# Layer-one mixing: recurrence without division, raw x turned, norm weights as columns, token factors applied late, attention output turned per group

## The diff under test

The norm's per-token factor is no longer put into x before the first product. Raw x is turned, `g_mix` is multiplied in as a column while the turned tile is split, and the factor is applied to what comes out: to the sums of rec, within the rope of q and k, to v, and to the gate sums (on GpSimd). The recurrence's sqrt term is computed as tanh times (1 + a squared) in one VectorE instruction after a ScalarE square, in place of add, reciprocal and multiply; both directions have their own buffers, its steps are placed by tables, and all eight of its weight tiles stay resident. The gate is taken in two halves; out1 runs on the output without its norm factor, which is multiplied in when the product is added to x, and so does out0. Each attention group's output is turned and split as soon as the next group's softmax runs. out0's chunks come in another order. A pair of buffers for small values is shared.

```diff
+OUT0_ORDER = (0, 2, 1, 3, 4, 5, 6, 7)
...
+PAIRS_AT = {2: (0,), 4: (1, 2), 5: (3,), 11: (4, 5), 12: (6, 7)}
+SIGMOIDS_AT = {3: (0,), 5: (1, 2), 6: (3,), 12: (4, 5), 13: (6, 7)}
+TANH_AT = {7: 0, 14: 1}
+EXP_AT = {8: 0, 9: 1, 15: 2, 16: 3}
+RATIO_AT = {9: 0, 10: 1, 16: 2, 17: 3}
+SQRT_AT = {10: 0, 11: 1, 17: 2, 18: 3}
+SCAN_AT = {11: 0, 12: 1, 18: 2, 19: 3}
...
# TensorE
+            def flip_x(f):
+
+                open_bank(side_bank(f), (flip_lo, f + 1))
+                if f == 0:
+                    for b in range(NB):
+                        e.wait_ge(x_in[b], 16)
+                turn(side_bank(f), [x[:, b, t * P:(t + 1) * P] for t in (2 * f, 2 * f + 1) for b in range(NB)]
+                     ).then_inc(flip_mm, 1)
...
             e.wait_ge(ident_in, 16)
-            norm_to_columns(0)
-            side.add(recurrence(), delay=4)
+            for f in range(8):
+                flip_x(f)
+            side.add(recurrence())
             for n in range(LT):
                 stacked_product("rec", n, h, h_groups(0), (conv, n + 1))
+                if n == 0:
+                    factor_on_all(0, (bc_in, 1))
                 side.step()
...
-                if j == 4:
+                if j == 7:
                     side.add(flip_k())
-                if j == 8:
+                if j == 9:
                     side.add(flip_q(0), rate=2)
-                if j == 9:
+                if j == 10:
                     side.add(attention_1(0))
-                    side.add(attention_1(1), delay=4)
+                    side.add(attention_1(1), delay=2)
...
-            open_bank(4, (rs_mean, 1))
-            e.wait_ge(ones_in, 1)
-            e.wait_ge(ylru_sq, 1)
-            for t in range(LT):
-                last = e.matmul(psum[4][:, 0:S], ones[:], h_sum[:, t, :], start=t == 0, stop=t == LT - 1)
-            last.then_inc(ysum_mm, 1)
...
+                if j == 1:
+
+                    open_bank(7, (rs_mean, 2))
+                    e.wait_ge(ylru_sq, 2)
+                    for b in range(NB):
+                        for t in range(LT):
+                            last = e.matmul(psum[7][:, b:b + 1], h_sum[:, t, b * P:(b + 1) * P], ones, start=t == 0, stop=t == LT - 1)
+                    last.then_inc(ysum_mm, 1)
+            for j in OUT0_ORDER:
+                rows_chunk("out0", j, *o_cols, lambda g, b: (ya_lo[b], 2 * g + 2),
+                           lambda n, b: [(x_add, X_ADD["out0"] + 2 * n + b + 1)])
+                side.step()
             side.finish()
-            e.wait_ge(ya_lo[0], 2)
-            for j in range(8):
-                rows_chunk("out0", j, h_hi, h_lo, [(ya_lo[1], 1), (ya_lo[1], 2)],
-                           lambda n, b: [(x_add, X_ADD["out0"] + 2 * n + b + 1)])
...
# ScalarE
+            e.wait_ge(cols_in, 16)
+            for d in range(2):
+                softplus(d)
+            for f in range(8):
+                flip_x(f)
+                if f == 3:
+                    split_to(0)
             e.activation(xn[:, 0, :], x[:, 0, :], ACT.Square, accum_out=first_sums[0]).then_inc(x_sq, 1)
-            norm_to_columns(0)
-            e.wait_ge(const_in, 48)
-            side.add(recurrence(), delay=4)
+            split_to(1)
+            factor_on_all()
+            side.add(recurrence())
...
+            def flip_o(b, g):
+
+                bank = psum[att_bank(b)]
+                e.wait_ge(o_rows[b], g + 1)
+                e.wait_ge(ya_mm[b], g + 1)
+                e.activation(bank[:, 2 * P:4 * P], q_rows[:, b, 256 * g:256 * g + 256], ACT.Square,
+                             accum_out=ya_sums[b][:, g:g + 1]).then_inc(ya_sq[b], 1)
+                if g + b == 0:
+                    e.wait_ge(lru_scan, 4)
+                for i in range(2):
+                    t = 2 * g + i
+                    hi = e.activation(o_cols[0][:, t, b * P:(b + 1) * P], bank[:, i * P:(i + 1) * P], ACT.Copy,
+                                      scale=col("g_attn_out", t))
+                hi.then_inc(ya_hi[b], 1)
...
# VectorE
             def recurrence():
...
-                    e.wait_ge(lru_tanh, r + 1)
-                    e.tensor_scalar(Q[:], T[:], 1.0, None, ALU.add).then_inc(*own.next())
-                    e.wait_ge(dve_step, own.n)
-                    e.reciprocal(Q[:], Q[:]).then_inc(*own.next())
-                    e.wait_ge(dve_step, own.n)
-                    e.tensor_tensor(T[:], T[:], Q[:], ALU.mult).then_inc(lru_ratio, 1)
...
+                    if step in RATIO_AT:
+                        r = RATIO_AT[step]
+                        d = r % 2
+                        e.wait_ge(lru_sq_in, r + 1)
+                        e.scalar_tensor_tensor(out=lru_t[d][:], in0=lru_sq[d][:], scalar=1.0, in1=lru_t[d][:],
+                                               op0=ALU.add, op1=ALU.mult).then_inc(lru_ratio, 1)
...
-            e.wait_ge(lru_scan, 4)
-            e.wait_ge(gelu_in, 1)
-            e.tensor_tensor(ylru[:], gate_c[:], h_sum[:], ALU.mult).then_inc(ylru_in, 1)
-            e.wait_ge(ysum_mm, 1)
-            mean_of(rs_bc[:], psum[4][:, 0:S], LW).then_inc(rs_mean, 1)
-            e.wait_ge(rs_sqrt, 1)
-            e.reciprocal(rs_bc[:], rs_bc[:]).then_inc(*own.next())
...
             for n in range(LT):
                 ahead("gate", n)
-                sum_of_halves(gate_c[:, n, :], "gate", n).then_inc(gate_in, 1)
-                side.step()
...
+                sum_of_halves(gate_c[:, n, :], "gate", n).then_inc(gate_sum, 1)
+                if n == 0:
+                    q_rows_of(1)
+                if n == 5:
+                    lru_rows(0)
+                if n == 7:
+                    lru_columns(0)
+                    lru_rows(1)
+                    lru_columns(1)
+                side.step()
...
# GpSimd
+            for n in range(LT):
+                e.wait_ge(gate_sum, n + 1)
+                e.tensor_tensor(gate_c[:, n, :], gate_c[:, n, :], rec_bc[:], ALU.mult).then_inc(gate_in, 1)
...
# DMA queue
+            e.dma_start(cols[:], A["cols"]).then_inc(cols_in, 16)
+            e.dma_start(ident[:], A["ident"]).then_inc(ident_in, 16)
             for b in range(NB):
                 e.dma_start(x[:, b, :], A["x"][:, b, :]).then_inc(x_in[b], 16)
-            load_gain("g_mix")
-            e.dma_start(ident[:], A["ident"]).then_inc(ident_in, 16)
             load_to(N_RAW - 1)
+            load_lru(0)
```

More of the change, by code:

```diff
@@ L102, in whole @@
         return [(s, j) for s in names for j in range(GEMMS[s].chunks)]
-    out = whole("rec", "qkv", "gate", "out1", "out0", "pq", *EXPERTS, "lat", "kr")
+    out = whole("rec", "qkv", "gate", "out1")
+    out += [("out0", j) for j in OUT0_ORDER]
+    out += whole("pq", *EXPERTS, "lat", "kr")
     out += [("dv", j) for j in range(4)]
@@ L280, in build @@
         rope_t = at("rope_t", o, [P, NB, 2, 64]); o += 4 * NB * 128
-        small = at("small", o, [P, 640]); o += 4 * 640
+        small = at("small", o, [P, 416]); o += 4 * 416
+        rec_bc = at("rec_bc", o, [P, S]); o += 4 * S
         SCR = (o + 63) // 64 * 64
@@ L420, in build @@
             head_cols[name, n, b] = (columns(w), columns(w), columns(w))
+        pick_cols = [head_cols["uq", 2, b][0:2] for b in range(NB)]
         def side_bank(k):
@@ L545, in recurrence @@
             def recurrence():
[L547 to L571, removed]
+                for step in range(LRU_STEPS):
+                    for m in PAIRS_AT.get(step, ()):
+                        d, tiles = pair_tiles(m)
+                        for i, n in enumerate(tiles):
+                            bank = 4 + m % 2 * 2 + i
+                            open_bank(bank, (lru_gate, 2 * m + i + 1))
+                            e.wait_ge(lru_w_in[n // 4], 64)
+                            e.wait_ge(conv, n + 1)
+                            for k in range(2):
+                                last = e.matmul(psum[bank][:, k * S:(k + 1) * S], lru_w[n][:, 2 * d + k, :],
+                                                c_cols[:, n, :], start=True, stop=True)
+                            last.then_inc(lru_mm, 1)
                     yield
@@ L603, in attention @@
                 yield
+                if amid is not None:
+                    amid()
                 yield
@@ L1020, in square_of, with out_squares, flip_x @@
                 return e.activation(waste, x[:, b, QUARTERS[q]], ACT.Square, accum_out=sums[:, q:q + 1])
+            def out_squares(n):
+                for b in range(NB):
+                    e.wait_ge(x_add, X_ADD["out0"] + 2 * n + b + 1)
+                    if n + b:
+                        e.wait_ge(x_sq, 2 * n + b + 1)
+                    square_of(b, n, quarter_sums[0][b], junk_y[:]).then_inc(x_sq, 1)
+            def flip_x(f):
+                e.wait_ge(flip_mm, f + 1)
+                for i in range(2):
+                    t = 2 * f + i
+                    hi = e.activation(h_hi[:, t, :], psum[side_bank(f)][:, i * S:(i + 1) * S], ACT.Copy, scale=col("g_mix", t))
```

(181 more changed lines are left out.)

347 lines of the change are left out of this document (121 added, 226 removed).

## The program it belongs to

```python
h = rms_norm(x, g_mix)
q, k, v, x_gate, x_rec = split(h @ w_in)
y_attn = windowed_gqa_sink(rope(q), rope(k), v, sink)
c = centred_depthwise_conv(x_rec, conv_w, conv_b)
h_rec = rg_lru(c, ..., reverse=False) + rg_lru(c, ..., reverse=True)
y_lru = gelu(x_gate) * h_rec
y = concatenate([rms_norm(y_attn, g_attn_out), rms_norm(y_lru, g_lru_out)])
x = x + y @ w_out
x = x + peer(rms_norm(x, g_ffn), ...)      # then the final norm, and the second layer

def rg_lru(x, w_a, b_a, w_x, b_x, lam, reverse):
    r, i = sigmoid(x @ w_a + b_a), sigmoid(x @ w_x + b_x)      # 64-wide blocks
    log_a = -8 * r * softplus(-lam)
    a, u = exp(log_a), sqrt(-expm1(2 * log_a)) * (i * x)
    return scan(h = a * h + u)                                  # along the tokens
```

## Where the time went without the edit

| what | value |
|---|---|
| time, median of 3 | 3429.76 us (3429.37 to 3433.55) |
| profiled execution's own time / its span | 3426.91 / 3425.1 us |
| TensorE busy | 3303.0 us, 96% of the span |
| VectorE / ScalarE / GpSimd busy | 2102.3 (61%) / 1516.8 (44%) / 189.2 us (6%) |
| mean granted TensorE clock | 0.988 of full |
| TensorE busy in the first three of 40 slices, in tenths | 6, 8, 8 |

### Its profile

One profiled execution on the slowest core, in us unless ns is written; L12 is line 12 of the kernel. 1 busy time (PEld: TensorE's weight loads), 2 busy tenths in 40 slices (PEclk: granted clock), 3 DMA queues, 4 the chain that ended last, 5 costly groups with the idle time before them and its releaser, 6 DMA issues.

```text
span 3425.1 us, 41908 instructions
## 1 busy us (share of the span) xinstructions
PE 3303.0 (96%) x17520; PEld 2824.6 (82%) x17520; DVE 2102.3 (61%) x2532; ACT 1516.8 (44%) x1707; POOL 189.2 (6%) x238
## 2 busy tenths in 40 slices
PE   6888999998999999999999999999999999999999
PEld 5676897877888888888888888778898888888887
DVE  6786589985555555555566666557656666545554
ACT  4554434443444444434343454544544444434442
POOL 0000003760000000000000001000000000000000
PEclk9998999999999999999999999999999999999999
DMA  5433444665556565655556554434455455555554
GB/s 200 160 117 129 160 151 169 188 212 196 217 184 221 183 223 185 218 188 213 192 210 232 192 186 176 172 128 148 172 185 196 173 188 194 195 189 183 187 192 172
DMA packets 103373, 631.68 MB, mean 184 GB/s; under 512 B 9873, under 2 KB 26897, under 8 KB 30609
## 3 DMA queue, kind: packets, MB, share of 16 engines
q1 hardware_dynamic: 103184, 629.00, 51.4%
HBM read 610.08 MB, written 18.87 MB: 184 GB/s over the span
## 4 chain that ended last, share of the span: by engine, by line
PE 90%; DVE 5%; ACT 3%; issue 2%; DMA 1%; POOL 0%; DVEq 0%; SPq 0%; ACTq 0%
PE bank L503 29%; PE bank L504 15%; PE bank L447 14%; PE bank L448 14%; PE bank L449 14%; PE bank L511 1%; PE bank L726 1%; ACT w_hi L971 1%; DVE w_lo L1555 1%; PE bank L616 1%; DVE hot L1963 1%; DVE lru_half L1680 1%; PE bank L555 0%; PE bank L866 0%; POOL small L2323 0%
## 5 line engine op out<-in xcount | busy, mean ns | idle before, releaser
L1555 DVE TENSOR_TENSOR w_lo<-w_raw,w_hi 128x2048 fp32r<-128x2048 f32 (+1 forms) x552 | 1262.9, 2288 | 934.6 <-ACT w_hi L971 934.6
L503 PE MATMUL bank<-h,w_hi 128*128 128x512 f32 x4224 | 1496.6, 399 | 17.3 <-DVE w_lo L1555 15.1
L971 ACT ACTIVATE w_hi<-w_raw 128x2048 fp32r<-128x2048 f32 (+1 forms) x552 | 1053.5, 1909 | 668.5 <-PE bank L449 507.8
L504 PE MATMUL bank<-h,w_lo 128*128 128x256 f32 x4224 | 1186.6, 281 | 0.0
L503 PEld LDWEIGHTS bank<-h,w_hi 128*128 128x128 f32 x4224 | 795.6, 188 | 207.8 <-issue 11.1
L504 PEld LDWEIGHTS bank<-h,w_lo 128*128 128x128 f32 x4224 | 800.7, 190 | 0.4
L447 PE MATMUL bank<-w_hi,hid_e_hi 128*128 128x512 f32 x896 | 348.9, 389 | 0.0
L448 PE MATMUL bank<-w_lo,hid_e_hi 128*128 128x512 f32 x896 | 348.6, 389 | 0.0
L449 PE MATMUL bank<-w_hi,hid_e_lo 128*128 128x512 f32 x896 | 348.6, 389 | 0.0
L447 PE MATMUL bank<-w_hi,h 128*128 128x512 f32 x608 | 244.4, 402 | 14.9 <-DVE w_lo L1555 9.3
L448 PE MATMUL bank<-w_lo,h 128*128 128x512 f32 x608 | 240.1, 395 | 0.0
(11 more groups left out here) (302 smaller groups left out, 3271.9 us busy)
## 6 DMA issues: line engine op xcount, KB each, us to landing
w_raw<-in_u_cols SPq DMA_DIRECT2D x128, 1024.0 KB, 4.8
w_raw<-in_v_rows SPq DMA_DIRECT2D x128, 1024.0 KB, 4.8
w_raw<-in_w_gu SPq DMA_DIRECT2D x88, 1024.0 KB, 4.8
w_raw<-in_w_down SPq DMA_DIRECT2D x44, 1024.0 KB, 4.8
w_raw<-in_w_gate SPq DMA_DIRECT2D x40, 1024.0 KB, 4.8
w_raw<-in_w_dil SPq DMA_DIRECT2D x24, 1024.0 KB, 4.8
w_raw<-in_w_out SPq DMA_DIRECT2D x16, 1024.0 KB, 4.8
w_raw<-in_w_pq SPq DMA_DIRECT2D x16, 1024.0 KB, 4.8
```

What stands on the lines that cost most here:

```text
L503: e.matmul(psum[g.bank[n]][:], hi[:, cut:cut + P], both, start=t == 0, stop=False)
L504: last = e.matmul(psum[g.bank[n]][:, 0:S], lo[:, cut:cut + P], a[:, t, 0, :], start=False, stop=t == g.tiles - 1)
L971: e.activation(w_hi[i % N_SPLIT][:, 0:n], w_raw[i % N_RAW][:, 0:n], ACT.Copy).then_inc(w_hi_in, 1)
L1555: e.tensor_tensor(w_lo[s][:, 0:n], w_raw[i % N_RAW][:, 0:n], w_hi[s][:, 0:n].bitcast(F32), ALU.subtract).then_inc(w_lo_in, 1)
```

## On the chip

Change in run time: -1.5%.

The changed kernel took 3382.29 us (median; 3378.37 to 3384.08) against 3431.66 us for the kernel before: 49.4 us less, a ratio of 0.9853 with a 95% interval of 0.9836 to 0.9870. Its profiled execution spans 3382.1 us, against 3425.1 us.

A forecast was written before the change was run, and what follows sets the result against it. TensorE was taken to bound the whole kernel, but to idle for VectorE and ScalarE chains in the first 400 us. Gains of 46 us less 5 us for new handshakes took 3429.8 to 3389 us, range 3366 to 3412.

The forecast's parts named there:

- That TensorE is held up by VectorE and ScalarE in the first 400 us, and that nothing changes behind: First 400 us: TensorE idles for chains on VectorE and ScalarE, nameable waits 57.8 us; after 400 us nothing changes.
- Divisions and the order of the recurrence: Reciprocals gone, recurrence products placed later: 7 of 9.3 us of split waits and 8 of 10.7 us before those products saved.
- The passage from the gate to out1: Before out1: waits for the gated, squared output (9.6 us) and its split rows (4.9 us) become short, 11 us saved.
- The start: Kernel start: turns need only x, not its norm, and the first split is done half-way through them; 6 us saved.
- Smaller waits: Waits for the attention's norm and for the recurrence's weights: another 8 us saved, by estimate.
- The clock: Fewer gaps keep TensorE's clock up: 6 us on L447's matmuls alone (416 against 389 ns), 6 us counted for all.
- New waits: New handshakes on the path (gelu halves through GpSimd, eight turns of attention output, reordered recurrence): 5 us taken off the gain.
- The strongest way to slower: Eight small attention turns each stall TensorE 4.9 us, 39 us, while half of 46 us comes: 3446 us; slower overall 0.06.

## Review

### Why the prediction was right, and where its terms were off

The prediction was 3389 us, 41 us faster, between 3366 and 3412; the kernel took 3382.3 us, 49.4 us faster. Up to the first product after the mixing ("the mark" below, from one profiled execution of each kernel) 50.3 us are won: TensorE is idle for 37.8 us less and busy for 12.5 us less.

The largest single cause of the gain is the removed division. With the division alone put back into the changed kernel it took 3404.1 us, and 23 of the 49 us were gone, 20.9 by the mark. VectorE serves the recurrence and the split of every weight chunk into high and low parts in one list; each of the four reciprocals of 6.55 us stood ahead of a split there, and with them back the chain that ended last runs over all four, where without them TensorE works through the qkv stage with no idle time. In the old order the removal alone gave 12.4 us, so some 10 of the 23 us come only together with the rest of the change; the intervals leave the size of that difference wide.

The other parts that were tried gave less each. The recurrence's weights kept resident gave 4.6 us in the kernel before. Undone in the changed kernel, the start with raw x cost 4.1 us (5.5 by the mark), and the late factor together with the gate in halves 4.7 us (9.4 by the mark); in the whole time the intervals of these two overlap with the changed kernel's. That is some 36 of 49 us, or 40 of 50 by the mark, a rough sum, since one part was added to the kernel before and the others were taken from the changed one. The rest was not isolated: the new places of the recurrence's steps, the attention output turned per group, the factor on q, k, v and the gate and the new order of out0's chunks were not undone alone. The traces show TensorE's waits at the recurrence's own products: 15.8 us before and 1.3 us after. In the old order 14.3 us are left without the division and 11.6 us with resident weights; in the new order 9.1 us come back with the division. So neither the removal nor the rest of the change takes these waits away alone; that it is the new places of the steps that the removal needs is likely, and not shown.

Point by point:

- That TensorE is held up by VectorE and ScalarE in the first 400 us, and that nothing changes behind: right. Its idle time up to the mark fell from 70.0 to 32.2 us; what lies behind the mark took 3024.9 us before and 3032.2 after, and 3023.8 to 3032.2 in five executions with the same instructions there.
- Divisions and the order of the recurrence, counted at 15 us (7 of the waits for splits, 8 of the waits before its products): the mechanism was right, the size too small. These two waits fell from 9.3 and 10.7 us to nothing and 1.3, which is 18.7 us, and the division alone cost 20.9 us by the mark when put back, 15.3 of idle time and 5.7 of slower work at a lower granted clock. The term was read from waits that name a split or a gate. With the division back TensorE's waits that name a split stay at 2.6 us; the delay shows at the recurrence's products and elsewhere, though the chain runs over splits behind reciprocals.
- The passage from the gate to out1, counted at 11 us: the waits went as said, 9.6 and 4.9 us down to 1.1, but undoing both parts cost 4.7 us in the whole time and 9.4 by the mark, so the term was too large by 2 to 6 us. The sum products (3.6 us) and a wait for an attention split (3.3 us) now stand inside out1, which became 3.8 us longer.
- The start, counted at 6 us: the first product did begin 6.5 us earlier, and then TensorE waited 2.4 us for the late factor, which the prediction had not seen; undoing it cost 4.1 us, 5.5 by the mark.
- Smaller waits, 8 us: too large. The recurrence's weight loads gave 4.6 us, while the wait for the attention norm (4.3 us) was replaced by one of the same size for a single group.
- The clock, 6 us, sized on one line of products: the mean granted clock of the mixing rose from 0.93 to 0.97 (full is 2.4 GHz, half 1.2 GHz), and busy time fell by about 9.5 us beside the smaller sum products. If all of that is the clock's, the term was too small by more than a third.
- New waits, 5 us: near. Attention outputs, their splits and statistics, and the norm factor make 12.3 us in the trace, of which 6.0 had a counterpart before (4.3 for the attention norm, 1.7 for the softmax's statistics).

The strongest way to slower, a stall of 4.9 us in each of the eight small attention turns, did not come: the trace shows 7.6 us for all of them.

The terms for idle time come to 35 us, new waits taken off, and 37.8 were measured; that this sum came nearer than its terms is partly luck, since terms too small (division and order) and too large (the passage, smaller waits) offset each other. The larger miss is TensorE's busy time, 6 us counted and 12.5 measured.

### What to carry to other kernels

Where an engine with one program-ordered list serves a weight stream and side work, the waits of its consumer that name it understate what a long instruction in that list costs: with the division back, the waits that name a split stayed at 2.6 us while 20.9 us were lost by the end of the mixing. The chain of waits shows such an instruction. In the first 400 us of the kernel before it ran over three of the four reciprocals (start, us, what), 19.7 us in all:

```profile
93.97 6.56 DVE lru_half L1680
133.48 6.56 DVE lru_half L1680
167.27 6.56 DVE lru_half L1680
```

That share is a pointer and not a price. In the old order the removal gave 12.4 us and in the new order it is worth 23 us, so here the same removal was worth more after its neighbours were mended. A gap that holds work of its own is worth less than its length, since that work has to go somewhere: with the passage from the gate to out1 undone, out1 began 17 us later, and 9.4 us were lost by the mark.

### What the runs showed of the hardware

VectorE's reciprocal of 128x1024 float32 took 6.55 us where a product of two tensors of that size takes 1.22 us, 5.4 times as long; the product in the kernel before:

```profile
L1682 DVE TENSOR_TENSOR lru_half<-lru_half,lru_half 128x1024 f32<-128x1024 f32 x4 | 4.9, 1225 | 0.1
```

The Trainium skill, page "VectorE: DVE Perf Modes", section "First, the fixed hardware budget", says that reciprocal runs as an iterative divide with a repeat count of 8; the trace's 5.4 times fits that, but no run here shows the repeats themselves.

A power of one number per partition (128x1) on GpSimd took 0.55 us in the kernel before and up to 2.58 us in the changed one (line, engine, operation, count: min/median/max in ns, first and last start). Before:

```profile
L2323 POOL TENSOR_TENSOR small<-small x2: 551/554/557, 10.6 to 11.1; 128x1 f32<-128x1 f32 x2
```

After:

```profile
L2423 POOL TENSOR_TENSOR small<-small x2: 551/1564/2578, 24.0 to 26.5; 128x1 f32<-128x1 f32 x2
```

On VectorE's timeline of the changed kernel (start, us, instruction) a weight split runs at just that time:

```profile
23.84 2.28 DVE L1610 TENSOR_TENSOR w_lo<-w_raw,w_hi 128x2048 fp32r<-128x2048 f32 x1
```

The slow power begins 0.1 us after the split does and ends 0.4 us after it, and TensorE's new wait of 2.4 us for the norm factor hangs on the two powers. With the norm before the turns, where no split runs beside them, both powers together took 1.07 us:

```profile
11.89 1.07 POOL L2423 TENSOR_TENSOR small<-small 128x1 f32<-128x1 f32 x2 [11.07 <-DVE small L1640]
```

The Trainium skill, page "SBUF — State Buffer", section "Terms", says that VectorE and GpSimd share a pair of ports that one of them holds for a whole instruction while the other is blocked; the trace agrees, with 2.58 against 0.55 us. No run here moved the split alone.
